# Cross attention in two pairs of heads, its output projection in two halves of the sum

**Profiler page.** How to read it: one execution, slowest core, us unless ns; L and a number is a source line. 1 busy time by engine, 2 the same in 40 slices (tenths; PEclk the granted TensorE clock), 3 DMA queues, 4 the chain that set the end, 5 groups by cost and what they waited for, 6 DMA issues and landing times.

```text
span 716.9 us, 12224 instructions; the slowest of 8 cores (709.4 to 716.9 us)
## 1 busy us (share of the span) xinstructions
PE 691.0 (96%) x5093; PEld 642.2 (90%) x5093; DVE 332.8 (46%) x735; ACT 198.5 (28%) x429; POOL 167.0 (23%) x111
## 2 busy tenths in 40 slices
PE   5999978999899999999999999999999999999996
PEld 4999978999799988888888898899999889999995
DVE  0872312235556343555545454462222322767775
ACT  4872103341520021213221131222102013443442
POOL 0312400604500430430070060000100003544542
PEclk9998998999999999999999999999999979999999
DMA  8995699404528541072130102106899939899960
GB/s 235 326 316 170 211 289 270 184 2 107 160 59 263 188 137 59 0 235 74 45 118 1 59 24 94 31 20 202 270 324 318 333 127 287 273 308 315 320 225 29
DMA packets 44133, 125.65 MB, mean 175 GB/s; under 512 B 4144, under 2 KB 15280, under 8 KB 43568
## 3 DMA queue, kind: packets, MB, share of 16 engines
q1 hardware_dynamic: 41280, 116.49, 52.7%
q10 hardware_dynamic: 2800, 8.39, 3.1%
HBM read 118.05 MB, written 6.82 MB: 174 GB/s over the span
## 4 chain that ended last, share of the span: by engine, by line
PE 90%; DVE 3%; DMA 3%; ACT 2%; issue 1%; POOL 0%; SPq 0%; DVEq 0%; POOLq 0%; ACTq 0%
PE ps L1235 18%; PE ps L818 8%; PE ps L919 4%; PE ps L907 4%; PE ps L906 4%; PE ps L908 4%; PE ps L802 4%; PE ps L800 4%; PE ps L801 4%; PE ps L863 4%; PE ps L984 3%; PE ps L1046 3%; PE ps L832 3%; PE ps L1063 2%; PE ps L1084 2%; PE ps L1179 2%
## 5 line engine op out<-in xcount | busy, mean ns | idle before, releaser
L1235 PEld LDWEIGHTS ps<-xg,tail_raw 128*128 128x128 f32 x832 | 96.3, 190 | 1.4
L1235 PE MATMUL ps<-xg,tail_raw 128*128 128x130 f32 x832 | 97.2, 275 | 0.0
L688 POOL TENSOR_SCALAR w_hi<-raw 128x1024 fp32r<-128x1024 f32 x22 | 25.9, 1176 | 215.3 <-PE ps L908 121.3
L906 PE MATMUL ps<-w_hi,h_hi 128*128 128x256 f32 x256 | 72.7, 284 | 0.0
L907 PE MATMUL ps<-w_lo,h_hi 128*128 128x256 f32 x256 | 72.4, 283 | 0.0
L908 PE MATMUL ps<-w_hi,h_lo 128*128 128x256 f32 x256 | 72.4, 283 | 0.0
L818 PE MATMUL ps<-h_own,raw 128*128 128x130 f32 x576 | 68.2, 275 | 1.2 <-DVE qp_lo L1478 1.0
L818 PEld LDWEIGHTS ps<-h_own,raw 128*128 128x128 f32 x576 | 66.6, 190 | 2.6 <-issue 2.1
L771 POOL TENSOR_TENSOR d_lo<-tail_raw,d_hi 128x1024 fp32r<-128x1024 f32 x22 | 53.0, 2410 | 48.2 <-ACT d_hi L2140 48.2
L690 POOL TENSOR_TENSOR w_lo<-raw,w_hi 128x1024 fp32r<-128x1024 f32 x24 | 60.0, 2501 | 10.0 <-ACT w_hi L1857 8.2
L1802 DVE TENSOR_TENSOR mm<-cv,ab 128x128 f32<-128x128 f32 x22 | 48.6, 2208 | 25.2 <-ACT cv L2133 25.2
(11 more groups left out here) (276 smaller groups left out, 1371.2 us busy)
## 6 DMA issues: line engine op xcount, KB each, us to landing
tail_raw<-w_stream SPq DMA_DIRECT2D x102, 512.0 KB, 8.1
raw<-w_stream SPq DMA_DIRECT2D x81, 512.0 KB, 5.9
x_by_token<-xt_st ACTq DMA_DIRECT2D x8, 512.0 KB, 8.9
wk<-w_stream SPq DMA_DIRECT2D x8, 512.0 KB, 11.8
raw<-x_by_token SPq DMA_DIRECT2D x8, 512.0 KB, 4.5
attn<-x SPq DMA_DIRECT2D x6, 512.0 KB, 14.7
raw<-w_stream SPq DMA_DIRECT2D x6, 256.0 KB, 9.7
x_more<-x SPq DMA_DIRECT2D x2, 512.0 KB, 11.2
```

Source lines behind the costliest of these rows:

```text
L906: pe.matmul(out_ap, hi[:, k, tokens], w_hi[:, place, k, :], start=(k == 0), stop=False)
L1235: last = pe.matmul(ps[:, pair_bank(key), j * Q:(j + 1) * Q], raw_tile(n)[:, k, :], source[:, k, :], start=(k == 0), stop=(k == NK - 1))
```

**Starting point.**

| | us |
|---|---|
| median of 3 runs | 720.88 |
| the runs | 717.46, 720.88, 775.45 |
| profiled execution, its time | 718.73 |
| profiled execution, span of its slowest core (core 5) | 716.9 |
| PE busy in that span | 691.0 (96%) |
| DVE busy, ACT busy | 332.8, 198.5 |
| share of PE in the chain that ended last | 90% |
| L1235 MATMUL, the 130-token projections, x832 | 97.2, mean 275 ns of one |

**Task.**

```python
X_HEADS = 4;  X_HD = D_MODEL // X_HEADS              # D_MODEL = 1024
q = (hq @ w_cq[l]).reshape(B, S, X_HEADS, X_HD)
s = jnp.einsum('bshe,bmhe->bhsm', q, mk).astype(jnp.float32) * X_HD ** -0.5
p = jax.nn.softmax(s, axis=-1)
o = jnp.einsum('bhsm,bmhe->bshe', p.astype(mv.dtype), mv).reshape(B, S, D)
x = x + o @ w_co[l]
h = rmsnorm(x, ffn_norm_g[l])
a, b = jnp.split(h @ w_up[l], 2, axis=-1)
```

**Patch.** The four heads are cut into two pairs. The scores of heads 0 and 1, of the own tokens and of the halo, come after the third query pair, and the fourth query pair follows them. Then come the transposes and values of heads 0 and 1, the scores of heads 2 and 3, the half of the output projection that sums over heads 0 and 1 (into four PSUM banks that stay open), the transposes and values of heads 2 and 3, and the other half of the sum. The halo's scores, softmax and transposes, one set for four heads before, are two sets for two heads each; the halo's exponential is taken straight from PSUM with the negated maximum as its bias.

```diff
--- before.py
+++ after.py
@@ -230,17 +230,24 @@
             diff_turns(turn, DIFF_H - 1)
     for v in range(NK // 2):
         project(("br_dil", v), W_BR_DIL + v)
+    def cross_outputs(g):
+        turn(("xp", g))
+        turn(("xph", g))
+        for h in (2 * g, 2 * g + 1):
+            project(("xo", h))
+
     for name, first in (("br_diff", W_BR_DIFF), ("out", W_OUT), ("cq", W_CQ), ("co", W_CO)):
         for v in range(NK // 2):
             done[first + 2 * v] = len(fill) + 1
             project((name, v), first + 2 * v + 1)
-        if name == "cq":
-            for key in (("xs", 0), ("xh",), ("xs", 1)):
-                project(key)
-            for key in (("xph",), ("xp", 0), ("xp", 1)):
-                turn(key)
-            for h in range(X_H):
-                project(("xo", h))
+            if name == "cq" and v >= 2:
+                g = v - 2
+                if g:
+                    cross_outputs(0)
+                project(("xs", g))
+                project(("xh", g))
+                if g:
+                    cross_outputs(1)
     for kind, f in ff_order():
         if kind == "a":
             done[FF_TILE[kind, f]] = len(fill) + 1
@@ -446,7 +453,7 @@
         xg_ok, sq_ok, sq_added, st_ss, st_ms, st_root, st_spread, st_scaled = (
             sem(n) for n in ("xg_ok", "sq_ok", "sq_added", "st_ss", "st_ms", "st_root", "st_spread", "st_scaled"))
         qpad_ok, xs_max, xs_neg, xs_exp, xs_prob = (sem(n) for n in ("qpad_ok", "xs_max", "xs_neg", "xs_exp", "xs_prob"))
-        xh_max, xh_exp, xh_rec, xh_prob = (sem(n) for n in ("xh_max", "xh_exp", "xh_rec", "xh_prob"))
+        xh_max, xh_exp, xh_prob = (sem(n) for n in ("xh_max", "xh_exp", "xh_prob"))
         conv0, conv1, conv2, gelu_ok, m_ok, m_rounded, m_ready = (
             sem(n) for n in ("conv0", "conv1", "conv2", "gelu_ok", "m_ok", "m_rounded", "m_ready"))
         d_rounded, d_ready, down_done = sem("d_rounded"), sem("d_ready"), sem("down_done")
@@ -1274,6 +1281,58 @@
                 last.then_inc(pj_ready, 1)
 
 
+            def halo_cross_scores(g):
+                key = ("xh", g)
+                wait_pair(key)
+
+                pe.wait_ge(qpad_ok, 2 * g + 2)
+                for e in range(2):
+                    for h in (2 * g, 2 * g + 1):
+                        last = pe.matmul(ps[32 * h:32 * h + 32, pair_bank(key), 0:MEM], qpad[:, 2 * h + e, :], mk[:, 2 * h + e, :],
+                                         start=(e == 0), stop=(e == 1))
+                last.then_inc(pj_ready, 1)
+
+            def cross_turns(g):
+                heads = (2 * g, 2 * g + 1)
+                pe.wait_ge(xs_prob, g + 1)
+                turn(("xp", g), [px[:, h, j * P:(j + 1) * P] for j in range(2) for h in heads])
+                key, rows = ("xph", g), slice(64 * g, 64 * g + 64)
+                pe.wait_ge(xh_prob, g + 1)
+                wait_turn(key)
+                for j in range(2):
+                    last = pe.transpose(ps[:, tb(key), j * 64:(j + 1) * 64], pxh[rows, j * P:(j + 1) * P], idn[rows, rows])
+                last.then_inc(tb_full, 1)
+
+            def cross_values(g):
+
+                pe.wait_ge(tb_free, TURN["xph", g] + 1)
+                for h in (2 * g, 2 * g + 1):
+                    key = ("xo", h)
+                    wait_pair(key)
+                    for e in range(2):
+                        for j in range(2):
+                            last = pe.matmul(ps[:, pair_bank(key), e * Q:(e + 1) * Q], mv[:, j, (2 * h + e) * P:(2 * h + e + 1) * P],
+                                             pxT[:, j, h, :], start=(j == 0), stop=(j == 1))
+                    last.then_inc(pj_ready, 1)
+
+            def cross_out(v, g):
+
+                key = ("co", v)
+                if g == 0:
+                    wait_pair(key)
+                for j in range(2):
+                    n = W_CO + 2 * v + j
+                    if g == 0:
+                        pe.wait_ge(*loaded(n))
+                    for k in range(4 * g, 4 * g + 4):
+                        if v == 0 and j == 0:
+                            pe.wait_ge(pair_free, pair_no(("xo", k // 2)) + 1)
+                        last = pe.matmul(ps[:, pair_bank(key), j * Q:(j + 1) * Q], raw_tile(n)[:, k, :], co[:, k, :],
+                                         start=(k == 0 and j == 0), stop=(k == NK - 1), skip_group_check=True)
+                if g:
+                    last.then_inc(pj_ready, 1)
+
+
             pe.wait_ge(mem_back, 32)
             for v in range(NK // 2):
                 project_pair(("cq", v), (W_CQ + 2 * v, W_CQ + 2 * v + 1), xg,
@@ -1282,36 +1341,19 @@
                     own_sums(0)
                 if v == 1:
                     own_spread(0)
-            cross_scores(0)
-            key = ("xh",)
-            wait_pair(key)
-
-            pe.wait_ge(qpad_ok, X_H)
-            for e in range(2):
-                for h in range(X_H):
-                    last = pe.matmul(ps[32 * h:32 * h + 32, pair_bank(key), 0:MEM], qpad[:, 2 * h + e, :], mk[:, 2 * h + e, :],
-                                     start=(e == 0), stop=(e == 1))
-            last.then_inc(pj_ready, 1)
+                if v == 2:
+                    cross_scores(0)
+                    halo_cross_scores(0)
+            cross_turns(0)
+            cross_values(0)
             cross_scores(1)
-            pe.wait_ge(xh_prob, 1)
-            turn(("xph",), [pxh[:, j * P:(j + 1) * P] for j in range(2)])
-            for g in range(2):
-                heads = (2 * g, 2 * g + 1)
-                pe.wait_ge(xs_prob, g + 1)
-                turn(("xp", g), [px[:, h, j * P:(j + 1) * P] for j in range(2) for h in heads])
-
-                pe.wait_ge(tb_free, TURN["xp", g] + 1)
-                for h in heads:
-                    key = ("xo", h)
-                    wait_pair(key)
-                    for e in range(2):
-                        for j in range(2):
-                            last = pe.matmul(ps[:, pair_bank(key), e * Q:(e + 1) * Q], mv[:, j, (2 * h + e) * P:(2 * h + e + 1) * P],
-                                             pxT[:, j, h, :], start=(j == 0), stop=(j == 1))
-                    last.then_inc(pj_ready, 1)
+            halo_cross_scores(1)
             for v in range(NK // 2):
-                project_pair(("co", v), (W_CO + 2 * v, W_CO + 2 * v + 1), co,
-                             None if v else lambda k: pe.wait_ge(pair_free, pair_no(("xo", k // 2)) + 1))
+                cross_out(v, 0)
+            cross_turns(1)
+            cross_values(1)
+            for v in range(NK // 2):
+                cross_out(v, 1)
             for kind, f in ff_order():
                 if kind == "b":
                     project_pair(("b", f), (FF_TILE["a", f], FF_TILE["b", f]), xg,
@@ -1763,25 +1805,38 @@
                 dve.tensor_tensor(px[:, heads, :], px[:, heads, :], x_rd[:, heads].unsqueeze(2).to_broadcast([P, 2, MEM]),
                                   ALU.mult).then_inc(xs_prob, 1)
 
+            def take_values_of(h):
+                dve.wait_ge(pj_ready, FILL["xo", h] + 1)
+                dve.tensor_copy(co[:, 2 * h:2 * h + 2, :], two(("xo", h))).then_inc(pair_free, 1)
+
+            def halo_max(g):
+                key, rows = ("xh", g), slice(64 * g, 64 * g + 64)
+                dve.wait_ge(pj_ready, FILL[key] + 1)
+                dve.tensor_reduce(xh_mx[rows], ps[rows, pair_bank(key), 0:MEM], AX_X, ALU.max).then_inc(xh_max, 1)
+                dve.wait_ge(xh_max, 2 * g + 1)
+                dve.tensor_scalar(xh_nm[rows], xh_mx[rows], -1.0, None, ALU.mult).then_inc(xh_max, 1)
+
+            def halo_norm(g):
+                rows = slice(64 * g, 64 * g + 64)
+                dve.wait_ge(xh_exp, g + 1)
+
+                dve.reciprocal(xh_rd[rows], xh_den[rows]).then_inc(pair_free, 1)
+                dve.wait_ge(pair_free, pair_no(("xh", g)) + 1)
+                dve.tensor_scalar(pxh[rows, :], pxh[rows, :], xh_rd[rows], None, ALU.mult).then_inc(xh_prob, 1)
+
             for v in range(NK // 2):
                 query(v)
-            cross_max(0)
-            cross_norm(0)
-            key = ("xh",)
-            dve.wait_ge(pj_ready, FILL[key] + 1)
-            halo_scores = ps[:, pair_bank(key), 0:MEM]
-            dve.tensor_reduce(xh_mx, halo_scores, AX_X, ALU.max).then_inc(xh_max, 1)
-            dve.wait_ge(xh_max, 1)
-            dve.tensor_scalar(pxh[:, :], halo_scores, xh_mx, None, ALU.subtract).then_inc(pair_free, 1)
-            dve.wait_ge(xh_exp, 1)
-            dve.reciprocal(xh_rd, xh_den).then_inc(xh_rec, 1)
-            dve.wait_ge(xh_rec, 1)
-            dve.tensor_scalar(pxh[:, :], pxh[:, :], xh_rd, None, ALU.mult).then_inc(xh_prob, 1)
-            cross_max(1)
-            cross_norm(1)
-            for h in range(X_H):
-                dve.wait_ge(pj_ready, FILL["xo", h] + 1)
-                dve.tensor_copy(co[:, 2 * h:2 * h + 2, :], two(("xo", h))).then_inc(pair_free, 1)
+                if v >= 2:
```

(37 more changed lines are left out.)

**Effect.** The kernel needs nearly the same time, 0.35% less.

| | before | after |
|---|---|---|
| median | 719.85 us | 717.16 us |
| ratio, 95% interval | | 0.9965 [0.9954, 0.9976] |
| profiled execution, span of its slowest core | 716.9 us (core 5) | 714.4 us (core 0) |
| spans of the eight cores, mean | 713.7 us | 711.7 us |
| first query matmul to first MLP matmul, by core | 42.87 to 47.01 us, mean 44.81 | 42.04 to 42.05 us, mean 42.05 |

The account below looks back on a forecast made before the run. TensorE was taken to bound this stretch, working almost without a break from query pairs to MLP. The terms 2.0 + 4.0 - 1.0 - 0.3 - 0.2 gave 4.5 us less, 716.4 us, range 712.5 to 720.5.

Parts of the forecast that it names:

- The idle time is hidden, 2.0 us: Between last scores and output projection: TensorE's 2.02 us wait for the halo softmax goes, both softmaxes hidden behind other matmuls.
- A second halo score pass costs 1.0 us: In the cross attention scores: a second halo pass adds about 1.0 us, as the single one took 1.07.
- Halo transposes and copies 0.3 us and a last copy 0.2 us; the waits for copied probabilities stay at 0.69 us: Two turns add about 0.3 us, the last value copy before the second half sum 0.2; one 0.69 us wait per pair stays.
- The values lose 2.0 us twice, 4.0 in all, and all of it is on the path that sets the end: Values of both head pairs: at full clock 16 records take 1.8 us, not 3.83 and 3.78, shortening the end-setting path 4.0.
- Strongest way to the other side: each of the two short waits still lowers the clock, 725 us: Waits among narrow transposes keep the clock low over output projection matmuls; two 10 us half-clock stretches lose 5 us each.
- The output weights have landed, and prefetch costs no wait: At the output projection: weights are already there; their slots come free later relative to the MLP, costing prefetch but no wait.

**Why the prediction was right in direction and range, and too high in its gain.**

The forecast was 716.4 us from 720.88, a gain of 4.5 us. Measured were 717.16 us and a gain of 2.5 us (ratio 0.9965 [0.9954, 0.9976]). That the two times are only 0.8 us apart is in part luck: the forecast was counted from a median of three executions that lay 1.0 us above the 719.85 us of 22. The range, 712.5 to 720.5 us, also held no gain at all.

**The main cause of the gain is that TensorE no longer stands idle for 2 us ahead of the transposes, and so keeps its clock at 2.4 GHz.** Before, after 2.02 us of idle time, the granted clock fell to 0.50 (1.2 GHz) on six of eight cores, for a different length on each, and rose again at the latest about when the output projection began. The stretch from the first query matmul to the first MLP matmul, which is all that the change touches, shows the cost: 44.81 us on average against 42.87 on the cores without a fall, so 1.94 us of the 2.76 that the change took out of it (42.05 us after). Filling the idle time of the kernel before with matmuls that compute nothing brought all eight cores to 42.87 us; putting the idle time back into the changed kernel, at either of its two places, brought the falls back on six and on seven cores. With the output projection in one pass the stretch took 43.70 us on the cores without a fall and 45.27 to 45.37 us on four with one (two more also met a clock of 0.81); with the first scores behind all queries it took 44.04 and 45.47 to 46.95 us, and with that idle time filled 44.05 to 44.07 us on all eight. The Trainium skill, TensorE: Matmul & The Clock Gate, Part 1, says that the throttled clock is the default and that activity releases it, with 1.2 and 2.4 GHz as its two levels. The traces agree: 0.50 and 1.00 in the stretches that lie inside one level, and 3.83 against 2.05 us for the same 16 records of values.

Point by point:

- *The idle time is hidden, 2.0 us.* Right. The softmax of heads 0 and 1 ended under the fourth query pair, that of heads 2 and 3 under the first half of the output projection, and TensorE waited for neither.
- *A second halo score pass costs 1.0 us.* Right: the pass for four heads took 1.07 us with 16 records of matmuls (an f32 matmul leaves two), each of the two for two heads 1.06 us with 8. The Trainium skill, TensorE: Matmul & The Clock Gate, "Why this matters for your kernels", says that small matmuls whose outputs start at different multiples of 32 partitions run at the same time; the trace agrees, four heads cost what two cost.
- *Halo transposes and copies 0.3 us and a last copy 0.2 us; the waits for copied probabilities stay at 0.69 us.* Nearly right in the sum, not term by term. On cores at full clock everything but the clock was forecast as -2.0 + 1.0 + 0.3 + 0.2 = -0.5 us and measured as -0.82 (42.87 to 42.05). The waits became 0.49 us each, and from the first transpose of a pair of heads to its first value it took 1.36 us twice, against 1.56 and 1.29 before: 0.1 us less, not 0.3 more. The output projection took 14.77 us in its two halves against 14.33 in one pass, 0.4 us and not 0.2.
- *The values lose 2.0 us twice, 4.0 in all, and all of it is on the path that sets the end.* This step failed. The 4.0 us were read from core 5, the slowest core, and for it they hold: it had lost 4.14 us to the clock (47.01 against 42.87). Two errors nearly cancel in them, though: 3.83 us by record was set against 1.8 us from one start to the next. From start to start the values took 3.62 us against 1.89, 3.5 us for both, and the transposes and the waits among them, which the forecast left out, had lost another 0.7 us. What failed is taking this core for the kernel. Only core 7 was like it; four cores had lost 1.4 to 2.6 us to the clock and two had lost nothing. Core 5 was slowest partly because its fall was the longest, and once that is mended another core ends last. Putting 42.05 us for the stretch of each core of the profiled execution before, and leaving the rest of it, core 4, which reached its first query 1.9 us after core 5 and had lost 1.5 us, ends last at 713.95 us: 716.3 - (44.40 - 42.05). That is 2.95 us below 716.9, not 5, and inside the measured 1.7 to 3.3 us. With the clock alone mended (42.87 us) the same estimate gives 714.77 us, 2.1 us of the 2.95.
- *Strongest way to the other side: each of the two short waits still lowers the clock, 725 us.* It did not happen. On all eight cores of the profiled execution two waits of 0.49 us among transposes left the clock at 1.00. That a low clock can last into the dense output projection was seen once the idle time ahead of the second transposes was put back: 14.99 to 15.10 us on three cores against 14.49 at full clock, up to 0.6 us and not 5.
- *The output weights have landed, and prefetch costs no wait.* Right. Transfers did run under the first half of the output sum (DMA share 0.54), but TensorE stood idle in neither half, and from the first MLP matmul to the last matmul the kernel took 112.3 to 112.8 us on every core before and 112.3 to 112.7 after.

The split into 1.94 us of clock and 0.82 us of order belongs to a chip that runs the dense stages at a clock of 1.00. On one whose MLP ran at a mean clock of 0.83 to 0.85 the kernel before with its wait filled gained nothing that can be told (0.9991 [0.9968, 1.0014]) and the change more (0.9937 [0.9917, 0.9958]). There the one pass of the output projection met the clock of 0.81 (15.41 us on average) and the two halves, between lighter work, did not; what makes up the rest was not settled. In time, as against the trace, the gain of the filling alone is not clear of zero on either chip where it was measured (0.9975 [0.9950, 1.0001] on the other).

**What to carry to other kernels.**

An idle wait of TensorE can cost its own length plus what the clock takes afterwards, here 1.9 us on average behind a wait of 2.0 us, and on a chip that ran its dense stages at 0.81 nothing that the time showed; a few matmuls without use in the wait show which part is clock. Before a stretch of the slowest core goes into a sum, read the same stretch on all cores: what only the slowest lost counts for the time only until the next core ends last. A half sum of a projection that is ready early is good cover for the softmax of the next heads, at about 0.4 us of its own here (14.77 us from the start to the end of both halves, 7.27 and 7.50, against 14.33).

**What the runs showed of the hardware.**

- An idle time of the same 2.0 us did not act alike on the cores of one execution. The price in the stretch of the kernel before was 0 on two cores, 1.4 to 2.6 us on four and 4.1 us on two; where it was paid, the transposes and the values ran at the low level. In both kernels with the idle time put back, at least one core again kept 1.00. Neighbouring cores fell apart from each other: with the output projection in one pass core 2 fell and core 3 did not. With the 2.0 us filled, the two waits of 0.69 us left the clock at 1.00 on all eight cores.
- Two of the chips showed a third value, 0.81, in long parts of the MLP, on one of them on all cores, with a mean clock of 0.83 to 0.85 in the MLP. The Trainium skill, TensorE: Matmul & The Clock Gate, Part 1, tells of a peak-current limit that takes a whole die to 13/16 of its clock, 0.8125; the rows of 0.81 agree with that value. With the whole die they do not agree: in one execution cores 4 and 5 ran the MLP from 640 to 660 us at 0.81 and cores 6 and 7 of the same die at 1.00, and in the others it was cores 2 to 5, or 0, 1, 6 and 7, always two neighbours together. On the chip where all cores had 0.81 in the MLP, the lighter transposes and values ran at 1.00.
